# Six tiles of one output projection, multiplied by halves of the array's rows or by parts of the tokens

**Profiler page.** The page is one execution under the profiler, slowest core; times in us unless marked ns, Lnnn a source line. Parts: engine busy times, 40 slices in busy tenths (PEclk is TensorE's granted clock), DMA queues, the critical chain, the costliest instruction groups (busy, mean ns, idle before and its releaser), DMA issues.

```text
span 3514.4 us, 61007 instructions
## 1 busy us (share of the span) xinstructions
PE 3289.6 (94%) x24576; PEld 3191.3 (91%) x24576; DVE 1908.4 (54%) x2317; ACT 1256.0 (36%) x1586; POOL 452.1 (13%) x400
## 2 busy tenths in 40 slices
PE   8999886868799999999999999997999999999997
PEld 8998885748789999999999899985999999999997
DVE  5446667574666554345544658746475543455544
ACT  5344443231353332233333534432453322333332
POOL 0017774000000000000000016760000000000000
PEclk9999997879999999999999999998999999999999
DMA  6543332000445554445544454554444444444443
GB/s 202 149 144 111 118 109 67 3 26 4 144 126 150 149 149 151 146 141 149 149 156 151 141 191 136 159 170 186 149 129 149 148 153 149 139 150 149 152 153 107
DMA packets 118806, 474.89 MB, mean 135 GB/s; under 512 B 13441, under 2 KB 15105, under 8 KB 115841
## 3 DMA queue, kind: packets, MB, share of 16 engines
q1 hardware_dynamic: 108864, 421.58, 39.0%
q10 hardware_dynamic: 9792, 51.18, 3.8%
HBM read 450.68 MB, written 22.03 MB: 135 GB/s over the span
## 4 chain that ended last, share of the span: by engine, by line
PE 87%; DVE 8%; ACT 2%; issue 1%; POOL 1%; DMA 0%; ACTq 0%; DVEq 0%; POOLq 0%
PE ps L356 50%; PE ps L360 25%; PE ps L320 1%; PE ps L325 1%; PE ps L330 1%; PE ps L1430 1%; PE ps L970 1%; PE ps L1394 1%; PE ps L1432 1%; PE ps L1379 0%; PE ps L1611 0%; PE ps L1909 0%; PE ps L948 0%; DVE rE L1220 0%; DVE hEa L899 0%
## 5 line engine op out<-in xcount | busy, mean ns | idle before, releaser
L296 ACT ACTIVATE w_hi<-raw 128x1024 fp32r<-128x1024 f32 (+1 forms) x756 | 841.8, 1114 | 1742.8 <-PE ps L360 1686.4
L356 PE MATMUL ps<-x_hi,w_hi 128*128 128x320 f32 x4768 | 1426.5, 313 | 37.0 <-DVE x_lo L557 26.2
L356 PE MATMUL ps<-x_lo,w_hi 128*128 128x320 f32 x4768 | 1417.3, 311 | 0.0
L304 DVE TENSOR_TENSOR w_lo<-raw,w_hi 128x1024 fp32r<-128x1024 f32 (+1 forms) x640 | 834.4, 1305 | 783.7 <-ACT w_hi L296 771.1
L356 PEld LDWEIGHTS ps<-x_hi,w_hi 128*128 128x128 f32 x4768 | 903.6, 190 | 46.1 <-issue 30.8
L356 PEld LDWEIGHTS ps<-x_lo,w_hi 128*128 128x128 f32 x4768 | 903.5, 189 | 0.9
L360 PE MATMUL ps<-x_hi,w_lo 128*128 128x320 f32 x4768 | 800.5, 310 | 10.0 <-POOL w_lo L304 9.9
L360 PEld LDWEIGHTS ps<-x_hi,w_lo 128*128 128x128 f32 x4768 | 726.0, 188 | 13.5 <-POOL w_lo L304 12.7
L304 POOL TENSOR_TENSOR w_lo<-raw,w_hi 128x1024 fp32r<-128x1024 f32 x116 | 299.8, 2592 | 1689.5 <-ACT w_hi L296 1688.0
L356 PE MATMUL ps<-u_hi,w_hi 128*128 128x320 f32 x1408 | 417.7, 311 | 8.3 <-DVE u_lo L623 8.3
L356 PE MATMUL ps<-u_lo,w_hi 128*128 128x320 f32 x1408 | 417.3, 310 | 0.0
(11 more groups left out here) (374 smaller groups left out, 2772.5 us busy)
## 6 DMA issues: line engine op xcount, KB each, us to landing
raw<-in_w_ffn_in SPq DMA_DIRECT2D x352, 512.0 KB, 3.6
raw<-in_w_ffn_out SPq DMA_DIRECT2D x128, 704.0 KB, 4.0
raw<-in_w_in_even SPq DMA_DIRECT2D x116, 512.0 KB, 3.6
raw<-in_w_in_odd SPq DMA_DIRECT2D x96, 512.0 KB, 3.6
raw<-in_w_out_even SPq DMA_DIRECT2D x32, 512.0 KB, 3.6
raw<-in_w_out_odd SPq DMA_DIRECT2D x32, 512.0 KB, 3.6
cS<-in_state_ret ACTq DMA_DIRECT2D x4, 2048.0 KB, 8.8
out_ret_s<-cS ACTq DMA_DIRECT2D x4, 2048.0 KB, 6.3
```

The source lines that it names most:

```text
L296: nc.scalar.activation(w_hi[s % 2][:, 0:g.kt, :], raw[s % 4][:, 0:g.kt, :], ACT.Copy)\
L304: eng.tensor_tensor(w_lo[s % 2][:, 0:g.kt, :], raw[s % 4][:, 0:g.kt, :], w_hi[s % 2][:, 0:g.kt, :].bitcast(f32), sub).then_inc(sem(f"split ...
L356: nc.tensor.matmul(out, w_hi[s % 2][:, k, :], x[:, kk, :], start=half == 0 and k == 0 and x is xh, stop=False)
```

**Starting point.**

| what | value |
|---|---|
| median of three runs | 3519.6 us (3517.79 to 3521.38) |
| the profiled execution, its time | 3516.25 us |
| its span in the trace | 3514.4 us |
| granted TensorE clock, mean | 0.963 of full speed |
| TensorE busy over the span | 3289.6 us (94%), 24576 products |
| VectorE, ScalarE busy | 54%, 36% |
| chain that ended last, largest lines | L356 50%, L360 25% of the span, both on TensorE |
| the stretch 2466 to 2492 us, inside `out_odd` | TensorE 26.00 of 26.00 us, weight loads 26.00, VectorE 12.14, ScalarE 11.16, granted clock 1.00, DMA share 0.50 |

**Computes.**

```python
def odd_mixer(h, pos, s_ret, s_conv, s_h, p, j):
    ...
    o = jnp.concatenate([o_c, o_d], axis=-1).astype(h.dtype)
    out = jnp.einsum('bte,ed->btd', o, p['w_out_odd'][j])
    return out, s_ret_new, conv_new, h_new

def run_trunk(x, pos0, st_hgrn, st_rwkv, st_shift, st_ret, st_conv, st_h, p):
    ...
        x = x + rms_norm(mix, p['norm_mix_post'][l])
```

**Modification.** In `out_odd`, from tile 4 on, two tiles of every four are multiplied in other ways. Tiles 4, 8 and 12 go by rows: each product becomes two, of partitions 0 to 63 into the tile's own bank and of partitions 64 to 127 into bank 6; VectorE copies the first sum to `M` and then adds the second. Tiles 6, 10 and 14 go by tokens: each product becomes two on all rows, of columns 0 to 191 and 192 to 319, into the same bank. The other tiles, and all other projections, are as before.

```diff
--- before.py
+++ after.py
@@ -331,6 +331,21 @@
                                           start=False, stop=c == 7 and kk == 1)
             mm.then_inc(sem("unit_done"), 1)
 
+        def in_rows(g, t):
+
+
+            return g is plan["out_odd"] and t >= 4 and t % 4 == 0
+
+        def products(g, t):
+
+
+            out = PS[(g.tile0 + t) % 4]
+            if in_rows(g, t):
+                return [(out[:, 0:T], slice(0, 64), slice(0, T)), (PS[6][:, 0:T], slice(64, P), slice(0, T))]
+            if g is plan["out_odd"] and t >= 4 and t % 4 == 2:
+                return [(out[:, t0:t1], slice(0, P), slice(t0, t1)) for t0, t1 in ((0, 192), (192, T))]
+            return [(out[:, 0:T], slice(0, P), slice(0, T))]
+
         def multiply_unit(pe, i, s, xh, xl, fill=None):
 
             g = owner[s]
@@ -345,7 +360,7 @@
             if half == 0 and tile >= 4 and not (g.lead and n < 14):
 
                 pe.wait_ge(sem("tile_out"), i * 4 + (tile - 3))
-            out = PS[tile % 4][:, 0:T]
+            parts = products(g, n // 2)
             for k in range(g.kt):
                 kk = half * g.kt + k
                 if fill is not None and not g.lead and n < 2 and kk % 2 == 0:
@@ -353,12 +368,14 @@
                     pe.wait_ge(sem("x_hi"), 8 * fill + c + 1)
                     pe.wait_ge(sem("x_lo_mix"), 8 * MIXES[fill] + c + 1)
                 for x in (xh, xl):
-                    nc.tensor.matmul(out, w_hi[s % 2][:, k, :], x[:, kk, :], start=half == 0 and k == 0 and x is xh,
-                                     stop=False)
+                    for o, r, t in parts:
+                        nc.tensor.matmul(o, w_hi[s % 2][r, k, :], x[r, kk, t],
+                                         start=half == 0 and k == 0 and x is xh and t.start == 0, stop=False)
             split_wait(pe, i, s)
             for k in range(g.kt):
-                mm = nc.tensor.matmul(out, w_lo[s % 2][:, k, :], xh[:, half * g.kt + k, :], start=False,
-                                      stop=half == 1 and k == g.kt - 1)
+                for o, r, t in parts:
+                    mm = nc.tensor.matmul(o, w_lo[s % 2][r, k, :], xh[r, half * g.kt + k, t], start=False,
+                                          stop=half == 1 and k == g.kt - 1 and t.stop == T)
             mm.then_inc(sem("unit_done"), 1)
 
         def multiply(pe, g, xh, xl, fill=None):
@@ -377,6 +394,10 @@
                     dve.tensor_tensor(dst, src, dst, add).then_inc(sem("tile_out"), 1)
                 elif g.lead:
                     dve.tensor_tensor(dst, src, rs, mult).then_inc(sem("tile_out"), 1)
+                elif in_rows(g, t):
+                    dve.tensor_copy(dst, src).then_inc(sem("row_part"), 1)
+                    dve.wait_ge(sem("row_part"), i + 1)
+                    dve.tensor_tensor(dst, PS[6][:, 0:T], dst, add).then_inc(sem("tile_out"), 1)
                 else:
                     dve.tensor_copy(dst, src).then_inc(sem("tile_out"), 1)
                 if stats is not None and t:
```

**Outcome.** The edit hardly moved the run time (+0.30%).

| | before | after |
|---|---|---|
| median | 3521.38 us (3517.79 to 3527.16, 7 runs) | 3531.94 us (3526.28 to 3535.55, 7 runs) |
| ratio, with its 95% interval | | 1.0030 (1.0019 to 1.0041) |
| span of the profiled execution | 3514.4 us | 3530.2 us |
| products on TensorE | 24576 | 24864 |

A forecast was written before the change was run, and what follows sets the result against it. TensorE was taken to bound the changed stage: 3519.6 us before, plus 11 for the second weight loads by tokens and 1 for changes between whole and half arrays, gave 3531.6 us, range 3525 to 3543.

The forecast's parts named there:

- 11 + 1: In the changed stage: 11 us for 144 products split by tokens, about 1 us for changes between whole and half arrays.
- the parts are bound by loads, 0.112 us each, read from another stage: Tiles by tokens: a pair takes 0.224 us, 0.077 more than now; over 144 products, 11 us.
- A slow rate of short parts: Tiles by tokens: parts stream no faster than unrounded float32 products, some 0.278 us a pair, 8 us more; no own chance.
- halves of the rows run side by side and cost nothing per pair: Tiles by rows: loads and products of both halves run together on TensorE, adding nothing per pair.
- About 1 us for changing between whole and half arrays: Tiles by rows: about 1 us in all for switching TensorE between whole and half arrays, an estimate.
- VectorE has room for a second evacuation: Tiles by rows: a copy's 0.49 us and a wait fit VectorE's idle time, 2.25 us waiting for ScalarE before a split.
- The dearer rivals: In the split tiles: slowly streaming short parts, 8 us more, or halves one after the other, 21 us more; no own chances.
- the way to end not slower: Tiles by tokens: loads under 0.112 us, only 0.013 us per extra start, 2 us, giving 3521.6; faster 0.03, within 0.2% 0.13.
- halves in succession: Tiles by rows: halves of these operands go one after the other, 144 x 0.147 = 21 us more; no own chance.
- cheaper loads: Tiles by tokens: loads cheaper than 0.112 us, so parts follow their columns and pay 0.013 us per extra start, 2 us.

The follow-up runs named there:

- the tokens alone: Tiles 6, 10 and 14 by tokens as in the change, tiles 4, 8 and 12 whole again, against the kernel before: 3528.41 us, ratio 1.0024.
- the rows alone: Tiles 4, 8 and 12 by rows as in the change, tiles 6, 10 and 14 whole again: 3518.97 us against 3519.73 before, ratio 0.9996.

**Why the prediction was right.**

The main cause of the 10.6 us is the second weight load of the products that were split by tokens. TensorE bounds the stage (the output projection of the odd layer's mixer), and before the change each load was hidden under a product of 320 columns, of which one started every 0.147 us. A product cut into 192 and 128 columns needs two loads of 128 columns of weights, each takes about 0.112 us, and by its columns neither part streams that long (0.088 and 0.059 us, an estimate from the 0.147). So the pair took 0.223 us, and 144 of them cost 144 x 0.076 = 11 us. With the tokens alone the kernel took 3528.4 us against 3519.7 before, and the stage grew by 11.1 us, from 113.7 (first product to last group of eight); with the rows alone it took 3519.0, and the stage grew by 1.2.

That 3531.6 us was forecast and 3531.9 measured is closer than the forecast could know. The kernel before, which entered the sum at 3519.6 us from three runs, had a median of 3521.4 over seven, the growth was 10.6 us in place of 12, and single runs of the kernel after lie between 3526.3 and 3535.6. What bears out the mechanism is the stage: 12.2 us longer, where 11 + 1 was forecast.

Point by point:

- *That the parts are bound by loads, 0.112 us each, read from another stage.* Right. The price came from float32 products of only 32 columns, too short for their columns to set the pace; loads of float32r weights turned out to cost the same, 0.223 us for two. Splitting the same products into 304 and 16 columns, which is as many loads and columns, took 0.253 us a pair, dearer than the even split: the long part takes 0.140 us (an estimate from its columns) and hides its successor's load, and the short one hides next to nothing of the next, 0.140 + 0.112. The loads start 0.11 and 0.14 us apart in turn, as this says. A slow rate of short parts or a fixed price of each instruction does not give that. A least distance of 0.112 us between any two products would; but in another stage of the kernel before four products that load only 64 columns of weights start 0.08 us apart. The Trainium skill, "TensorE: Matmul & The Clock Gate", LDWEIGHTS, puts a load at the columns divided by 1.2 in ns, so 107 ns for 128, and says that rows don't matter. The trace agrees within 5%: half of 0.223 is 0.112 us per load. On the rows it agrees too: loads of 64 rows last 184 ns in the trace where those of 128 rows last 188 (successive loads overlap, so a load lasts longer than the distance to the next).
- *That halves of the rows run side by side and cost nothing per pair.* Right. The evidence was pairs of float32 halves in another stage, which started 0.01 us apart and did not wait for each other. Here sixteen halves took the same 1.34 us as eight whole products, and with nine tiles by rows in place of three, and none by tokens, the stage took 114.8 us in place of 114.9. Nothing is gained by it either: a half streams the same 320 columns, and the two make only what the whole array made.
- *About 1 us for changing between whole and half arrays.* Right, but by luck in its size, since no row stood behind it. Measured: six changes of 0.20 us, 1.2 us.
- *That VectorE has room for a second evacuation.* Right. From 2440 to 2540 us it waited for ScalarE's part of the split for 32.9 us in the kernel before and 33.9 after, and TensorE waited for no other engine there.
- *The dearer rivals and the way to end not slower.* A slow rate of short parts would have made a pair 0.278 us, halves in succession would have added 21 us, and cheaper loads would have left 0.16 us a pair. The measured 0.223 us and 1.34 us per sixteen halves exclude all three.

What stays open: the whole-kernel differences fall short of the stage's by 1.6 to 2.9 us (10.6 of 12.2 for the change, 8.7 of 11.1 for the tokens alone, 12.7 of 15.4 for 304 and 16 columns, and 0.8 and 1.7 us faster where three and nine tiles by rows make the stage 1.2 longer). Each time the stage's figure lies within the interval of the whole-kernel ratio, or just above it (15.4). For the four experiments part of the gap goes with the granted clock: the 31 runs of the kernel before had 0.9622 on average, the ten of each experiment 0.9629 to 0.9633, and over these 71 runs 0.001 more clock went with 1.7 us less. Put to an equal clock, an estimate, the differences are 9.7 and 14.1 us for the two splits by tokens and 0.4 us for the two by rows, which leaves 0.7 to 1.3 us, with a standard error of 0.6 each. Why the clocks differed, and whether the rest is more than chance, isn't shown.

**What to carry to other kernels.**

In these traces a product on TensorE is free of its weight load only while the product before it streams at least as long as a load takes: 0.112 us for 128 columns of weights, against 0.147 for 320 columns. Cutting a product along its streamed columns repeats the load. Then count loads and not columns alone: each part takes the longer of its own columns and the load of the next. Cutting it along the array's rows, into two banks, loads and multiplies the halves side by side and adds nothing per pair. It gains nothing either when both halves stream the same columns, and each tile needs a second evacuation (0.49 us), for which VectorE had room here. Keep such tiles together, for it is the change between whole and half arrays that costs, 0.20 us each.

**What was not expected of the hardware.**

That an uneven split costs more than an even one was worked out before it was run, but it isn't plain from a busy share: TensorE was busy for all of 90.00 us from 2440 to 2530 us both with whole products and with 304 and 16 columns, and in that stretch the records are 616 products with whole ones and 640 with the uneven parts, of which many carry 16 columns. And the change between whole and half arrays was regular: 0.2 us at each of the six, in both directions, half of it before the first product's start and half after. That product's load begins only with the product itself and hides behind nothing.
